# Order of the first loads, place of the decay tables and split of the first norm's evictions in a hybrid Fourier and retention layer

### What is the reference?

```python
h_c = modulate(rms_norm(ctx, g_pre), shift_c, scale_c)          # context, 256 tokens
_, _, st_fwd, st_bwd = retention of the context's k, v          # initial states
h = modulate(rms_norm(x, g_pre), shift, scale)                  # 2048 tokens x 1024
f_in, f_gate, q, k, v, r_gate = split(h @ w_in)                 # w_in 1024 x 3072
q, k = axial_rotary(q) * QK_SCALE, axial_rotary(k)              # 4 heads of 128
ret = chunked retention of q, k, v, both directions, decays from decay_logit
y = concat([fourier_branch(f_in, f_gate, w_fourier),
            group_norm(ret) * gn_gain * silu(r_gate)]) @ w_out
out = x + gate * rms_norm(y, g_post)
# shift, scale, gate = split(silu(c) @ w_ada + b_ada)           # w_ada 1024 x 3072
```

### Which lines change?

The eight small constants come as one array of 128 x 588 values in the first load. Twelve buffers hold tiles of `x` in place of eight, and four hold scaled tiles in place of two. Loads of `x` from the fifth tile wait for the fifth slice of `w_ada`, and from the ninth tile for the first head's slice of `w_in`. The decay tables (`TAB`) come first in the order, and tiles 6 and 7 are squared and scaled before the first projection. ScalarE evicts two of a group's eight pieces (`ACT_EV`), DVE six; before, they took four each. The second head's weights wait for scaled tile 11 (13 before); the gate columns of `w_ada` and the third head's weights wait for tile 19 (15 before).

```diff
+SMALL = {"cT": 24, "bT": 24, "gpre": 8, "gn": 4, "dl": 8, "idx": 8, "pn": 256, "qn": 256}
...
+        self.small_all = v32(take(4 * 588), 588)
...
         self.xa = [v32(o_mix + d, 1024) for d in (12288, 20480, 24576, 28672)] + [
-            v32(o_WINF + 4096 * i, 1024) for i in range(4)]
+            v32(o_WINF + 4096 * i, 1024) for i in range(4)] + [v32(o_WINR + 16384 + 4096 * i, 1024) for i in range(4)]
...
-        self.xn0 = [v16(o + 20480, 1024), v16(o + 22528, 1024)]
-        self.junk0 = v16(o + 18432, 1024)
+        self.xn0 = [v16(o + 14336 + 2048 * i, 1024) for i in range(4)]
+        self.junk0 = v16(o + 22528, 1024)
...
+ACT_EV = (0, 1)
...
-    dma(out=M.cT, in_=M.cT_d).then_inc(s.up("cT", by=16), 16)
+    dma(out=M.small_all, in_=M.small_d).then_inc(s.up("small", by=16), 16)
     for u in range(20):
         g, t = u // 4, u % 4
         if u == 4:
-            for out, in_ in ((M.bT, M.bT_d), (M.gpre, M.gpre_d), (M.pn, M.cd["c_pn"]), (M.idx, M.cd["c_idx"]),
-                             (M.dl, M.dl_d.partition_broadcast(128)), (M.gn, M.gn_d), (M.qn, M.cd["c_qn"])):
-                dma(out=out, in_=in_).then_inc(s.up("small", s.total.get("small", 0), by=16), 16)
+            q.wait_ge(("wada4",))
         if u == 8:
-            q.wait_ge(("wada7",))
-        if u >= 8:
-            q.wait_ge(("xn0", u - 8))
+            q.wait_ge(("winr0", 0))
+        if u >= 12:
+            q.wait_ge(("xn0", u - 12))
...
-    q.wait_ge(("xn0", 13))
+    q.wait_ge(("xn0", 11))
     load_head(0, 1)
-    q.wait_ge(("xn0", 15))
+    q.wait_ge(("xn0", 19))
     dma(out=M.WADG, in_=wada_v[:, :, 2048:3072]).then_inc(s.up("wadg", by=16), 16)
     load_head(0, 2)
...
-NORM_FIRST = [("SQ", 0), ("SQ", 1), ("RS", 0), ("SCL", 0), ("SCL", 1), ("SQ", 2), ("SQ", 3), ("RS", 1), ("XT", 0),
-              ("XT", 1), ("SCL", 2), ("SCL", 3), ("XT", 2), ("XT", 3), ("TAB",), ("SQ", 4), ("SQ", 5), ("ADA",),
-              ("EV", 0), ("RS", 2), ("SCL", 4), ("SCL", 5)]
-NORM = {0: [("SQ", 6), ("XT", 4), ("XT", 5)], 1: [("SQ", 7), ("RS", 3), ("SCL", 6), ("SCL", 7)],
-        2: [("SQ", 8), ("XT", 6), ("XT", 7), ("EV", 1)], 3: [("SQ", 9), ("RS", 4)], 4: [("SCL", 8), ("SCL", 9)],
+NORM_FIRST = [("TAB",), ("SQ", 0), ("SQ", 1), ("RS", 0), ("SCL", 0), ("SCL", 1), ("SQ", 2), ("SQ", 3), ("RS", 1), ("XT", 0),
+              ("XT", 1), ("SCL", 2), ("SCL", 3), ("XT", 2), ("XT", 3), ("ADA",), ("EV", 0), ("SQ", 4), ("SQ", 5), ("RS", 2),
+              ("SCL", 4), ("SCL", 5), ("SQ", 6), ("SQ", 7), ("RS", 3), ("SCL", 6), ("SCL", 7)]
+NORM = {0: [("XT", 4), ("XT", 5)], 1: [("XT", 6), ("XT", 7), ("EV", 1)], 2: [("SQ", 8)], 3: [("SQ", 9), ("RS", 4)], 4: [("SCL", 8), ("SCL", 9)],
...
-            for ic in (0, 1, 4, 5):
+            for ic in ACT_EV:
                 act(dst[:, ic, c0:c0 + 512], psb[4 + ic // 2][:, ic % 2 * 512:ic % 2 * 512 + 512], ACTF.Identity,
...
-            if u >= 2:
-                q.wait_ge(("xT0", u - 2))
+            if u >= 4:
+                q.wait_ge(("xT0", u - 4))
...
-            for ic in (2, 3, 6, 7):
+            for ic in [k for k in range(8) if k not in ACT_EV]:
                 ts(dst[:, ic, c0:c0 + 512], psb[4 + ic // 2][:, ic % 2 * 512:ic % 2 * 512 + 512],
```

More of the change, by code:

```diff
@@ L1 @@
+import itertools
 import numpy as np
@@ L93 @@
 CONST_SHAPES = {"c_ident": [128, 128], "c_R1": [128, 2048], "c_M": [128, 288], "c_CS": [128, 256],
-                "c_cos": [128, 1024], "c_sin": [128, 2048], "c_pn": [128, 256], "c_idx": [128, 8],
-                "c_qn": [128, 256]}
+                "c_cos": [128, 1024], "c_sin": [128, 2048]}
+SMALL = {"cT": 24, "bT": 24, "gpre": 8, "gn": 4, "dl": 8, "idx": 8, "pn": 256, "qn": 256}
 class Sems:
@@ L170, in __init__ @@
         self.ctx = din("ctx", [NB, LC, D])
-        self.cT_d = din("cT", [128, 24])
         self.wada_d = din("w_ada", [D, 3 * D])
-        self.bT_d = din("bT", [128, 24])
+        self.small_d = din("c_small", [128, 588])
         self.bgate_d = din("b_gate", [D])
-        self.gpre_d = din("g_preT", [128, 8])
         self.gpost_d = din("g_post", [D])
@@ L178, in __init__ @@
         self.wf_d = din("w_f", [4, 128, 128])
-        self.dl_d = din("dlog", [8])
-        self.gn_d = din("gnT", [128, 4])
         self.wout_d = din("w_out", [D, D])
@@ L207, in __init__ @@
         o_SIN = take(4096)
-        o_pn = take(1024)
-        o_idx = take(32)
+        self.small_all = v32(take(4 * 588), 588)
         o_dl = take(32 * 6)
         o_kq = take(24 * 4)
-        o_cT = take(96)
         o_siluT = take(48)
-        o_bT = take(96)
-        o_gpre = take(32)
-        o_gn = take(16)
         o_adaT = take(192)
@@ L220, in __init__ @@
         o_S0 = take(2 * 4096)
-        o_qn = take(1024)
         self.eps = v32(take(4), 1)
@@ L251, in __init__ @@
         self.QD = v16(o_QD, 1024).rearrange("p (h s n) -> p h s n", h=4, s=2)
-        self.qn = v32(o_qn, 256)
         self.R1 = v16(o_R1, 2048).rearrange("p (r c) -> p r c", r=16)
@@ L255, in __init__ @@
         self.SIN = v16(o_SIN, 2048).rearrange("p (t d) -> p t d", t=NT)
-        self.pn = v32(o_pn, 256)
-        self.idx = v32(o_idx, 8)
-        self.dl = v32(o_dl, 8)
         self.e1 = v32(o_dl + 32, 8)
@@ L263, in __init__ @@
         self.kq = v32(o_kq, 24)
-        self.cT = v32(o_cT, 24)
         self.siluT = v16(o_siluT, 24)
-        self.bT = v32(o_bT, 24)
-        self.gpre = v32(o_gpre, 8)
-        self.gn = v32(o_gn, 4)
+        self.cT, self.bT, self.gpre, self.gn, self.dl, self.idx, self.pn, self.qn = [
+            self.small_all[:, c - n:c] for c, n in zip(itertools.accumulate(SMALL.values()), SMALL.values())]
         self.adaT = v32(o_adaT, 48)
@@ L362, in sp_program @@
             src = M.x[0, n * 128:(n + 1) * 128, :]
-        dma(out=M.xa[u % 8], in_=src).then_inc(s.up("xa%d" % (u % 8), u, by=16), 16)
+        dma(out=M.xa[u % 12], in_=src).then_inc(s.up("xa%d" % (u % 12), u, by=16), 16)
     q.wait_ge(("xn0", 19))
@@ L564, in XT @@
                 for k in range(4):
-                    q.wait_ge(bank.take(4 + k, "h%d" % (k % 2), g, 2 * k + 1))
+                    q.wait_ge(bank.take(4 + k, "h0" if 2 * k + 1 in ACT_EV else "h1", g, 2 * k + 1))
             q.wait_ge(("xn0", u))
@@ L568, in XT @@
                 ins = e.transpose(out=psb[4 + ic // 2][:, ic % 2 * 512 + t * 128:ic % 2 * 512 + t * 128 + 128],
-                                  in_=M.xn0[u % 2][:, ic * 128:(ic + 1) * 128], identity=M.ident)
+                                  in_=M.xn0[u % 4][:, ic * 128:(ic + 1) * 128], identity=M.ident)
             ins.then_inc(s.up("xT0", u), 1)
         def CP(h):
-            q.wait_ge(("winr%d" % h, 0), ("h0", CTX_GROUP, 5), ("h1", CTX_GROUP, 7))
+            q.wait_ge(("winr%d" % h, 0), ("h0", CTX_GROUP, 1), ("h1", CTX_GROUP, 7))
             for bb in range(NB):
@@ L636, in P @@
             else:
-                q.wait_ge(("h0", GROUP_OF_X[t // 4], 5), ("h1", GROUP_OF_X[t // 4], 7), ("winr%d" % h, 0))
+                q.wait_ge(("h0", GROUP_OF_X[t // 4], 1), ("h1", GROUP_OF_X[t // 4], 7), ("winr%d" % h, 0))
             q.wait_ge(bank.take(t % 2, "qkv", b, h, t))
@@ L905, in TAB @@
         def TAB():
-            q.wait_ge(("small", 96))
+            q.wait_ge(("small",))
             act(M.e1, M.dl, ACTF.Exp, scale=-1.0).then_inc(s.up("e1"), 1)
@@ L923, in SQ @@
         def SQ(u):
-            q.wait_ge(("xa%d" % (u % 8), u))
+            q.wait_ge(("xa%d" % (u % 12), u))
             if u:
@@ L928, in SQ @@
                 q.wait_ge(("sd0", u // 2 - 2))
-            act(M.junk0, M.xa[u % 8], ACTF.Square, scale=1.0 / 32,
+            act(M.junk0, M.xa[u % 12], ACTF.Square, scale=1.0 / 32,
                 accum_out=M.ssq[u // 2 % 2][:, u % 2:u % 2 + 1]).then_inc(s.up("ssq0", u), 1)
@@ L1053, in out @@
         out_order(b, OUT=OUT, ORS=ORS, SQ=SQ, RS=RS)
-    q.wait_ge(("cT",))
+    q.wait_ge(("small",))
     act(M.siluT, M.cT, ACTF.Silu).then_inc(s.up("siluT"), 1)
@@ L1123, in SCL @@
             q.wait_ge(("rs0", u // 2))
-            if u >= 2:
-                q.wait_ge(("xT0", u - 2))
-            ts(M.xn0[u % 2], M.xa[u % 8], M.rs[u // 2 % 2][:, u % 2:u % 2 + 1], None, ALU.mult).then_inc(
+            if u >= 4:
+                q.wait_ge(("xT0", u - 4))
+            ts(M.xn0[u % 4], M.xa[u % 12], M.rs[u // 2 % 2][:, u % 2:u % 2 + 1], None, ALU.mult).then_inc(
                 s.up("xn0", u), 1)
         def ADA():
-            q.wait_ge(("adaP",), ("small", 96))
+            q.wait_ge(("adaP",), ("small",))
             chain(e.tensor_reduce(out=M.adaT, in_=ps[0][:, 0:384].rearrange("p (k j) -> p j k", k=8), op=ALU.add,
@@ L1361 @@
         "w_ada": w_ada, "w_in": f(w_in[:, head_columns()]), "w_out": w_out, "w_f": w_fourier,
-        "bT": f(b_ada.reshape(24, 128).T), "b_gate": f(b_ada[2048:3072]),
-        "g_preT": f(g_pre.reshape(8, 128).T), "g_post": g_post,
-        "dlog": f(decay_logit.reshape(8)), "gnT": f(ret_gn_gain.reshape(4, 128).T),
-    }
-    shared.update(consts)
```

(9 more changed lines are left out.)

### Where does the old version spend its time?

One profiled execution on the slowest core, in us unless ns is written; L12 is line 12 of the kernel. 1 busy time (PEld: TensorE's weight loads), 2 busy tenths in 40 slices (PEclk: granted clock), 3 DMA queues, 4 the chain that ended last, 5 costly groups with the idle time before them and its releaser, 6 DMA issues.

```text
span 792.9 us, 13653 instructions; the slowest of 8 cores (788.1 to 792.9 us)
## 1 busy us (share of the span) xinstructions
PE 622.6 (79%) x4272; PEld 359.6 (45%) x4272; DVE 402.8 (51%) x919; ACT 417.1 (53%) x790; POOL 105.7 (13%) x301
## 2 busy tenths in 40 slices
PE   0217757878878887879988898978888779799994
PEld 0204445645545544545444454645545445344442
DVE  0043445665675763312366665675656643223676
ACT  3066972475283663554577746373755724553432
POOL 4000011221112112000011121213122130000000
PEclk9999888999999999999999999999999998999998
DMA  8997392039984008350189996003000072600594
GB/s 180 167 266 200 74 152 42 1 57 189 171 126 73 1 2 133 90 123 1 55 179 212 190 129 87 2 1 107 1 1 1 1 126 56 140 1 1 195 303 165
DMA packets 31313, 79.36 MB, mean 100 GB/s; under 512 B 3846, under 2 KB 14598, under 8 KB 31116
## 3 DMA queue, kind: packets, MB, share of 16 engines
q1 hardware_dynamic: 15996, 49.62, 24.3%
q0 software_dynamic: 15248, 28.88, 24.1%
HBM read 77.99 MB, written 25.17 MB: 130 GB/s over the span
## 4 chain that ended last, share of the span: by engine, by line
PE 51%; ACT 16%; DVE 12%; issue 10%; DMA 7%; another core or an unknown queue 2%; POOL 1%; DVEq 1%; ACTq 0%; SPq 0%; POOLq 0%
ACT R L880 14%; PE ps L640 13%; PE ps L710 11%; PE ps L524 7%; DVE R L1072 5%; DVE R L1080 4%; DMA R<-w_ada 4%; PE ps L624 3%; PE ps L647 3%; DMA R<-R 2%; PE ps L579 2%; PE ps L667 2%; ACT L880 2%; DVE R L1077 1%
## 5 line engine op out<-in xcount | busy, mean ns | idle before, releaser
L880 ACT ACTIVATE R<-ps 128x384 bf16<-128x384 f32 (+6 forms) x366 | 216.8, 623 | 316.3 <-PE ps L640 113.4
L640 PE MATMUL ps<-R 128*128 128x384 bf16 x1024 | 193.0, 339 | 26.3 <-DMA R<-w_in 16.6
L640 PEld LDWEIGHTS ps<-R 128*128 128x128 bf16 x1024 | 99.3, 101 | 88.6 <-issue 37.7
L1072 DVE TENSOR_TENSOR R<-R 128x1024 bf16<-128x1024 bf16 (+4 forms) x212 | 112.2, 567 | 49.8 <-ACT R L880 41.3
L710 PE MATMUL ps<-R 128*128 128x512 bf16 x512 | 113.3, 379 | 0.0
L1080 DVE SCALAR_TENSOR_TENSOR R<-R,ps 128x128 f32<-128x128 f32 x240 | 83.2, 347 | 58.2 <-DVE R L1080 27.3
L488 POOL CAST R<-R 128x128 bf16<-128x128 f32 x240 | 70.3, 293 | 267.1 <-DVE R L1080 267.0
L880 ACT ACTIVATE R<-R 128x512 bf16<-128x512 bf16 (+7 forms) x164 | 96.4, 624 | 13.1 <-DMA R<-x 9.2
L1072 DVE TENSOR_TENSOR R<-ps,R 128x512 bf16<-128x512 f32 (+2 forms) x82 | 50.7, 635 | 78.7 <-PE ps L553 65.1
L710 PEld LDWEIGHTS ps<-R 128*128 128x128 bf16 x512 | 49.3, 98 | 57.4 <-issue 0.9
L624 PE MATMUL ps<-R 128*128 128x512 bf16 x256 | 63.8, 394 | 0.0
(11 more groups left out here) (70 smaller groups left out, 507.3 us busy)
## 6 DMA issues: line engine op xcount, KB each, us to landing
R<-x SPq DMA_DIRECT2D x48, 512.0 KB, 6.7
out<-R POOLq DMA_DIRECT2D x16, 512.0 KB, 8.6
out<-R SPq DMA_DIRECT2D x16, 512.0 KB, 4.4
R<-w_in POOLq DMA_DIRECT2D x6, 1024.0 KB, 18.3
R<-w_ada POOLq DMA_DIRECT2D x8, 512.0 KB, 24.0
R<-w_out POOLq DMA_DIRECT2D x2, 2048.0 KB, 17.3
R<-R SPq DMA_DIRECT2D x64, 64.0 KB
R<-ctx SPq DMA_DIRECT2D x4, 512.0 KB, 7.2
```

The lines of the kernel that those rows point to most:

```text
L640: ins = e.matmul(ps[t % 2][:, 0:384], M.hT[:, ic, t * 128:(t + 1) * 128], W(ic, 1024 + h * 512, 1408 + h * 512), start=ic == 0, stop=ic == 7)
L880: return e.activation(out=out, in_=in_, func=func, **kw)
L1072: return e.tensor_tensor(out=out, in0=in0, in1=in1, op=op)
```

### What were the times without the change?

| | |
|---|---|
| time, median of 3 runs | 792.49 us (792.04 to 796.35) |
| profiled execution, its own time | 794.46 us |
| its span (slowest core, core 7) | 792.9 us |
| spans of the 8 cores | 788.1 to 792.9 us |
| mean granted TensorE clock by core | 0.961 to 0.974 |
| PE busy | 622.6 us (79%) |
| ACT busy | 417.1 us (53%) |
| DVE busy | 402.8 us (51%) |
| POOL busy | 105.7 us (13%) |

### Faster or slower?

The edit saved 1.5% of the run time.

The kernel with the change takes 0.9854 of the time before, 95% interval 0.9806 to 0.9901. On 792.49 us that is 780.9 us, 11.6 us less. A second measurement of the same kernel gave 0.9860 (0.9837 to 0.9884). The plain medians of the first comparison, 794.42 and 790.25 us, hold slower runs, with one die at a lower granted clock, that the ratio leaves out.

What follows compares the result with a forecast made beforehand. Loading was taken to bound the front, then ScalarE head 0: minus 7.5 us for the weights' slice, minus 2 for evictions, 1 given back by late tiles; sum minus 8.5 us, near 784 us, range 777 to 789.5.

Steps and rivals of the forecast that it cites:

- both mechanisms: Front and head 0: the first `w_in` slice lands sooner, minus 7.5 us; fewer ScalarE evictions, minus 2 us.
- The slice of weights: Before the first projection: 2 MB less ahead of the `w_in` slice, about 8 us at 268 GB/s; counted minus 7.5 us.
- The small constants: Front of the kernel: decay tables started only at 42.33 us, held by `c_qn`; no gain in the queue was counted.
- The other input ready by about 47 us: Before the first projection: `w_ada` done near 42, affine chain 1.3 us, six DVE evictions 3.2 us, so about 47.
- Tables before the loads end: Before the first projection: moving the decay tables takes 6 us from ScalarE before that point.
- ScalarE's evictions, counted at 2 of 7.8 us: Head 0, bound by ScalarE: two evictions fewer in five groups, 7.8 us; only some end a wait, so minus 2 us.
- Late tiles 8 to 11, one microsecond given back: After the first `w_in` slice: tiles 8 to 11, now behind it beside the constants, may give back 1 us.
- The rival that named this wait as a chain of stalls: ScalarE's square of tile 8 waits, later groups stall, tile 19's held weights come late: 797 us; chance of slower 0.05.
- Slack of the later weights: Later loads: the `w_ada` gate columns and the third head's weights have slack; no time was counted for them.

### Why was the prediction right, and where its sizes were off?

The forecast was 784 us, 8.5 us less, in a range of 777 to 789.5. Measured were 780.9 us, 11.6 us less. The direction and both mechanisms were right. One term was a little too large and the other too small by half or more, so the sum came nearer than its parts.

The main cause of the gain is in two parts, both in the first 112 us of 792. First, the first head's slice of `w_in` gets through the DMA engines sooner, and the first projection starts at 51.6 us in place of 58.0 (medians of eight cores). With the two new waits of the `x` queue (tiles 4 to 7 behind the fifth slice of `w_ada`, tiles 8 to 11 behind the awaited slice of `w_in`) taken out of the changed kernel, that start went to 55.3 us and 4.2 us of the gain were lost; with the waits alone in the old kernel it was 54.5 us and the gain 2.7 us. Second, ScalarE evicts two pieces of a group and not four. With that alone undone, 5.4 us were lost. Each of these losses is known to 2 to 3 us. The rest of the 11.6 us was not undone piece by piece; the single load of the small constants is the one other part that moved the first projection.

**The slice of weights.** The prediction said that 2 MB less ahead of it, at 268 GB/s, is 8 us, with a landing at 49 to 50 us, and counted 7.5. Measured: the projection started 6.4 us sooner, at 51.6. The step that mis-sized it is the use of one common rate. The two queues don't share by bytes. DMA queues of the kernel before on core 1, first from 20 to 42 us, then from 42 to 50 us; the columns are packets, MB and share of 16 engines:

```profile
q0 software_dynamic: 1032, 3.02, 84.3%
q1 hardware_dynamic: 1043, 0.72, 15.2%
```

```profile
q1 hardware_dynamic: 448, 1.63, 62.5%
q0 software_dynamic: 453, 0.46, 42.2%
```

In both stretches their packets are equal in number to about 1%, though not in size: they take turns packet by packet, whatever the packets hold. A packet of `x` is about 3.6 KB (1.63 MB over 448) and one of the weights about 1 KB, so while both had work the weights got a fifth of the bytes. The slice is 1,024 KB, so about 1,000 such packets, and on the slowest core (core 7) six of the eight tiles of `x` landed before it, from 44.3 to 56.5 us, and the last two after it, at 59.8 and 64.3. In the changed kernel four of them landed from 39.7 to 47.9 us (core 4) and the slice had the last 4 us to itself. There it did not get 268 GB/s either: from 46 to 48 us, core 1, almost all that moved were 342 of its packets, 0.35 MB, about 175 GB/s. The Trainium skill, "DMA: Bandwidth & Descriptors", section "Queues, rings and completion order", says that each DMA engine goes round its queues at packet granularity; the equal counts agree, though whether the profile's packets are the unit meant there isn't shown.

**The small constants.** The prediction had their delay (tables held until 42.33 us by `c_qn`) and counted nothing for it in the queue. In turns with `w_ada`, seven loads of 128 rows each took from about 19 to 42 us, and from 20 to 42 us the queue moved only 0.72 MB; tiles 4 to 7 were pushed from the stretch of `w_ada` into that of the weights. The waits alone in the old kernel, with the seven loads kept, reached 54.5 us; the changed kernel with one load in the place of the seven started at 51.5 us. Those two kernels differ in the evictions and the norm order too, but in both (core 1) it was `w_in` that released the first projection. The seven loads were not put back into the changed kernel. The Trainium skill's page "DMA: Bandwidth & Descriptors", section "Rules for kernel authors", advises to coalesce many small transfers into one; here that agrees, by the queue time that packets took, not by bytes.

**The other input ready by about 47 us.** Right: the first group was evicted at 47.15 us. Six pieces took 2.80 us and not the 3.2 that six times 537 ns makes: in a row each adds 0.47 us, less than the 537 ns that one is listed with.

**Tables before the loads end.** The prediction took 6 us from ScalarE's list before the first projection. They do leave it, but the early place as such is worth nothing that shows: with the tables after the fourth tile again, and one load, the ratio was 0.9864 against 0.9860.

**ScalarE's evictions, counted at 2 of 7.8 us.** This is the mis-sized term. Undone alone it cost 5.4 us. The profiles put 4.4 to 5.1 us of loss between the first projection and the second head's context projection, and another 1.2 to 1.8 before the first projection that the evictions don't explain. The prediction reasoned that DVE needs 3.2 us a group where ScalarE needed 3.1, so that few hand-overs gain. That held for the second group and the fifth, where both engines start together (2.79 us for four pieces on ScalarE, 2.81 for six on DVE). It overlooked that at the third and fourth they don't: ScalarE reached the context's group 1.1 us after DVE (100.50 and 99.40 us) and then took 2.79 us for its half, so the next projection came 5.62 us after the transposes began. In the changed kernel it came after 4.44 us. Two such hand-overs are worth about 2.2 us. The rest fits pieces taken from ScalarE's list, which was busy 25.78 of 30 us in that stage, but was not followed piece by piece. Up to two microseconds of it may go with TensorE's clock: with four pieces each, 32 matmuls of the context projection took 5.32 us on five cores, at a granted clock of 0.57 on one of them, and 3.65 us on the others, as on every core of the changed kernel.

**Late tiles 8 to 11, one microsecond given back.** About so: on the slowest core ScalarE waited 0.73 us for a tile of `x`, until 62.81 us. The rival that named this wait as a chain of stalls did not come true. The constants behind the weights were felt too: the first rotation waited 3.41 us for `w_f` until 69.60 us on DVE; whether that reached the end was not tried.

**Slack of the later weights** (the gate columns of `w_ada` and the third head's). Right: the lead of 13.6 us at the second head's context projection was 13.9 us at the third's (168.1 against 182.0 us), though the load of the third head's weights was issued 2 to 4 us later than before.

**Four tiles normed first.** It was not in the prediction's sum. Without it the stretch from the first projection to the first gate projection grows from 9.3 to 11.9 us, yet the kernel took 0.9846 of the time before, against 0.9854 and 0.9860 with it; a loss of more than about 1 us lies outside these intervals. Why the later stages gave it back is open.

### What carries over to other kernels?

When two DMA queues have work at once, count packets and not bytes. Here the queue with packets of 1.0 KB got a fifth of the bytes beside one with 3.6 KB, and seven loads with tiny rows held a queue for 23 us. Hold bulk loads back behind the one that an engine waits for, and pack small constants into one array. Where two engines evict together, balance the time at which they end, with the start that each one's list allows, and not only the time that their pieces take.

### What did the runs show of the hardware?

Two queues moved equal numbers of packets as long as both had work: 1,032 and 1,043 from 20 to 42 us with 2.9 KB and 0.7 KB each, 448 and 453 from 42 to 50 us with 3.6 and 1.0 KB.

Packets of 1 KB moved fewer bytes even with the engines to themselves: 342 of them, 0.35 MB (about 175 GB/s), from 46 to 48 us in the changed kernel. In the same 2 us the kernel before moved 0.56 MB (282 GB/s), where half the packets held 3.6 KB. Both are core 1.

The same 32 matmuls, after the same 3.1 us of idle time, took 5.32 us on one core and 3.65 us on another of one execution, at granted clocks of 0.57 and 1.00. Where a stage's time is compared between kernels, the clock in it has to be compared too.

An early loss need not show at the end. With tiles 6 and 7 normed late the first sample's Fourier projection began 3.8 us later than in the first profile of the changed kernel (282.2 against 278.4 us) and the span ended 1.3 us sooner. The granted clock, averaged over the eight cores, was 0.962 between 620 and 680 us there, and 0.944 and 0.936 in the two profiles of the changed kernel, and from 280 to 340 us 0.962 against 0.925 and 0.944. Full clock is 2.4 GHz and the lower level 1.2 GHz, so a mean of 0.962 is about 8% of a stretch at the lower level, and 0.925 is 15%. That goes with the shorter later stages; what made the clock differ was not tried.
